# Weight chunks laid out in HBM in runs of 4 KB instead of 2 KB, in a four-layer trunk on eight cores

## The chip, the cores and the metric

The kernel runs on the eight cores of one Trainium2 chip. Each core works on its own sequence and its own 16 sample streams with the same weights, and no core waits for another. The metric is the device time of the slowest core in microseconds. A core has five engines with an instruction queue each: PE (matrix products), DVE and ACT (elementwise work), POOL and SP. All five can start DMA transfers, which 16 DMA engines carry out beside the compute.

## The reference

The reference is one inference step of a trunk of four layers, `x <- x + post_norm(mixer(pre_norm(x)))`, each with one input projection from 1024 to 6 x 512 columns and one output projection from 1024 to 1024. Cut to what matters here:

```python
def even_layer(x, ...):                 # layers 0 and 2
    z = jnp.einsum("btd,de->bte", rms_norm(x, pre_g), w_in)
    zb, zc, zh, ga, p, gb = jnp.split(z, 6, axis=-1)
    ya = zb * conv3(zc * zh) * silu(ga)                      # short gated convolution
    yb = scale * W_grp(mean_w(p) - p) * silu(gb)             # causal pooling, windows 2/4/8/16
    return x + rms_norm(concat(ya, yb) @ w_out, post_g)

def odd_layer(x, ...):                  # layers 1 and 3
    z = jnp.einsum("btd,de->bte", rms_norm(x, pre_g), w_in)
    u, v, gc, za, zb, gd = jnp.split(z, 6, axis=-1)
    yc = u * (tril(W_s) @ layer_norm(v) + b) * silu(gc)      # gating inside chunks of 128 rows
    yd = silu(layer_norm(dwconv31(za * sigmoid(zb)))) * silu(gd)
    return x + rms_norm(concat(yc, yd) @ w_out, post_g)
```

A core computes 2048 prompt rows and 128 sample rows, and also returns the new states of the convolutions and of the pooling.

## The kernel before

**Steps.** Each layer runs over nine steps: four of 256 prompt rows, one of the 128 sample rows, and four more of 256 prompt rows. The layers follow each other, so there are 36 steps. The order of every engine's instructions is written out by hand in one function per engine (`pe_program`, `act_program`, `dve_program`, `pool_program`, `sp_program`), and the functions meet in semaphores.

**Weights.** A layer's weights are eight chunks: six blocks of 512 columns of `w_in` (chunks 0 to 5) and two of `w_out` (6 and 7). A chunk has 1024 rows (eight k tiles of 128) by 512 columns, 2 MB of f32 in HBM. It is converted to bf16 by the transfer and lands as 1 MB in one of the 12 slots of `RING`, 128 partitions by 8 k tiles by 512. `load_chunk` (L1087 to L1096), on POOL's queue, starts one DMA for a chunk. The k tiles of a partition lie in HBM 128 rows apart, so a chunk is 1024 runs (128 partitions by 8 k tiles), each 2 KB where it is read and 1 KB where it is written. Chunks 0 to 7 are loaded at the kernel's start, without a wait. Two more come at each of the steps b = 1 and b = 2 of a layer, and four at the last step of a layer, each after the last use of the chunk that had the slot. There are 32 chunks, so layer 3 loads none of its own beyond those four at the end of layer 2.

**Who waits for a chunk.** In the first step of a layer PE waits for each chunk's semaphore before it uses it (L307, L319, L341). At the start of the kernel SP also waits for chunk 3 (L1280) before it loads the rows of step 1 (tiles 2 and 3), and for chunk 7 (L1283) before the next rows and the constants.

**Other transfers.** SP's queue loads the rows of x (`XT`, tiles of 128 rows by 4 KB; `x_load`, L1200 to L1206), stores them after a step (`x_store`, L1208 to L1216), and in odd layers makes the shifted copies of `XEB` into `BIG` that the 31-tap convolution reads (L1252 to L1257, four DMAs of 128 runs a step). PE's convolution (`conv`, L413) waits for these copies and for a free PSUM unit, and what follows it on PE's queue waits behind it. POOL also starts three other transfers that convert: `pool_w` (128 runs of 2 KB read, L1154) and the sample history `st_d` (128 runs of 7680 bytes read and 3840 written, L1185, once in each odd layer).

Of the kernel before, what the change touches and what calls it, by code (L numbers as in the profile page):

```python
# [39 lines left out]
NSLOT = 12  # L40
# [70 lines left out]
def emit(known):  # L111
# [3 lines left out]
    def din(name, shape):  # L115
        return nc.dram_tensor(name, shape, F32, kind="ExternalInput").ap()
# [9 lines left out]
    st_dn = din("st_dn", [2, 16, 30, 512])  # L126
    norm_pre = din("norm_pre", [4, 128, 1024])
    norm_post = din("norm_post", [4, 128, 1024])
    w_in = din("w_in", [4, 6, 8, 128, 512])
    w_out = din("w_out", [4, 2, 8, 128, 512])  # L130
    pool_w = din("pool_w", [2, 128, 512])
    sgu_w = din("sgu_w", [128, 1024])
    sgu_w8 = din("sgu_w8", [128, 64])
# [21 lines left out]
    def sb(name, shape, dt=F32):  # L155
        return es.enter_context(nc.sbuf_tensor(name, shape, dt))

    RING = sb("RING", [128, NSLOT, 8, 512], BF16)
# [72 lines left out]
    RINGS = [made["ring%d" % j] for j in range(NSLOT)]  # L231
# [854 lines left out]
    def pool_program(p):  # L1086
        def load_chunk(n):  # L1087
            if n >= 32:
                return
            l, c = n // 8, n % 8  # L1090
            if n >= NSLOT:
                old = steps[9 * ((n - NSLOT) // 8) + 8]
                name = PARTS[old.par][(n - NSLOT) % 8]
                p.wait_ge(*S.pp.at((old.si, name if name[0] != "o" else "out1")))
            src = (w_in[l, ORDER[l % 2][c]] if c < 6 else w_out[l, c - 6]).rearrange("k p f -> p k f")
            p.dma_start(out=RING[:, n % NSLOT, :, :], in_=src).then_inc(*RINGS[n % NSLOT].up(n, 16))  # L1096

        def pre(st):
            if st is None:
# [56 lines left out]
        for n in range(6):  # L1156
            load_chunk(n)
        pool_weights(0)
        for n in range(6, 8):
            load_chunk(n)  # L1160
        p.wait_ge(*S.setup.at("all"))
        pre(steps[0])
        for st in steps:
# [3 lines left out]
            if st.ends:  # L1167
                for c in range(4):
                    load_chunk(st.chunk0 + NSLOT + c)
# [154 lines left out]
def build_program():  # L1324
    _, known = emit(None)
    nc, _ = emit(known)
    return nc
# [76 lines left out]
```

## Time and profile before

| | |
|---|---|
| median of 3 runs (lowest to highest) | 1157.08 us (1155.68 to 1161.26) |
| profiled execution | 1154.02 us |
| its span on the slowest core (core 2) | 1152.9 us |
| spans of the other cores | 1141.6 to 1152.7 us |
| PE busy | 1083.9 us, 94% of the span |
| DVE, ACT, POOL busy | 61%, 39%, 16% |
| chunk DMAs: 24 of w_in, 8 of w_out | 1024 KB written each |

The page's first part gives each engine's busy time. Its third part lists the DMA queues by packets, written megabytes and the time their packets took; a packet here is one run. The queue q0 holds what POOL starts, q1 what SP starts, and q10 ACT's transposing DMAs. The fourth part follows the chain of work that ended last backwards from the end. The idle times of PE and what ended them are the view of waits.

### The profile page before, as it was taken

The page shows a single profiled execution, that of the slowest core. Times are in us where ns is not written, and L with a number is a line of the kernel's source. Part 1 is how long each engine was busy: PE and PEld are TensorE (multiplying, and loading weights), DVE is VectorE, ACT ScalarE, POOL GpSimd, SP SyncE. Part 2 cuts the span into 40 slices and gives each one's busy share as a digit, 9 for nine tenths or more (in the row PEclk, how much of TensorE's full clock was granted, in tenths as well). Part 3 has the DMA queues.
Part 4 walks back from the last instruction along what each step waited for, and adds up shares of the span by engine and source line. Part 5 has one row for each costly group of instructions (what it writes and reads, how often), then busy time and mean ns, then how long its engine had stood idle before and what let it go on. Part 6 is the DMA issues. An engine that isn't in the chain of part 4 may idle for free.

```text
span 1152.9 us, 27740 instructions; the slowest of 8 cores (1141.6 to 1152.9 us)
## 1 busy us (share of the span) xinstructions
PE 1083.9 (94%) x10803; PEld 840.7 (73%) x10840; DVE 704.9 (61%) x1040; ACT 453.6 (39%) x742; POOL 180.0 (16%) x340
## 2 busy tenths in 40 slices
PE   4499999999999998999999999999989999899996
PEld 3377778777677876777787877877767877677783
DVE  2367887777455554555577778777734556555545
ACT  2234343333344443443444434333334434443423
POOL 3002220112111111111201222111210111121101
PEclk9799999999999998999999999999999999999998
DMA  9968844336939847555693775334594444754321
GB/s 166 177 149 147 184 135 106 85 90 123 205 104 199 160 136 184 109 116 110 137 184 94 147 133 164 111 74 98 101 218 127 106 126 115 176 119 112 93 69 74
DMA packets 96641, 151.70 MB, mean 132 GB/s; under 512 B 32608, under 2 KB 66272, under 8 KB 96480
## 3 DMA queue, kind: packets, MB, share of 16 engines
q1 hardware_dynamic: 37312, 108.83, 33.2%
q0 software_dynamic: 33856, 34.80, 22.9%
q10 hardware_dynamic: 25344, 6.29, 3.6%
q8 instruction: 87, 1.43, 0.5%
q14 instruction: 42, 0.34, 0.1%
HBM read 115.57 MB, written 40.50 MB: 135 GB/s over the span
## 4 chain that ended last, share of the span: by engine, by line
PE 77%; DMA 11%; SPq 3%; issue 3%; DVE 2%; ACT 2%; POOL 1%; ACTq 1%; DVEq 0%; POOLq 0%
PE U L313 49%; PE U L343 15%; PE U L413 5%; DMA BIG<-XEB 4%; DMA RING<-w_in 3%; PE U L323 3%; SPq L1257 2%; PE HT L375 2%; DMA H<-HB 1%; DMA XT<-xp 1%; PE ML L444 1%; PE ML L423 1%; PE U L457 1%; DMA BIG<-sgu_ln_b 1%; PE U L399 1%
## 5 line engine op out<-in xcount | busy, mean ns | idle before, releaser
L313 PE MATMUL U<-H,RING 128*128 128x256 bf16 (+1 forms) x6336 | 680.6, 268 | 8.8 <-DMA RING<-w_in 5.5
L313 PEld LDWEIGHTS U<-H,RING 128*128 128x128 bf16 x6336 | 591.0, 98 | 79.6 <-issue 12.6
L343 PE MATMUL U<-RING,YB 128*128 128x512 bf16 x1038 | 230.1, 379 | 2.7 <-DVE YB L817 1.1
L343 PEld LDWEIGHTS U<-RING,YB 128*128 128x128 bf16 x1056 | 102.9, 98 | 123.4 <-issue 4.3
L1105 POOL TENSOR_SCALAR SM<-SM 128x2 f32<-128x2 f32 (+1 forms) x36 | 9.1, 252 | 573.5 <-ACT HB L537 573.5
L774 DVE SCALAR_TENSOR_TENSOR HB<-XT,SM,GPRE 128x1024 bf16<-128x1024 f32 x68 | 84.5, 1282 | 20.2 <-POOL SM L1108 13.6
L556 ACT ACTIVATE T<-U 128x1024 bf16<-128x1024 f32 x68 | 69.5, 1022 | 66.9 <-PE U L343 54.7
L787 DVE SCALAR_TENSOR_TENSOR XT<-U,SM,XT 128x1024 f32<-128x1024 f32 x68 | 87.3, 1284 | 13.5 <-DVE U L784 11.6
L784 DVE TENSOR_TENSOR U<-U,GPOST 128x1024 f32<-128x1024 f32 x68 | 83.4, 1227 | 9.2 <-ACT T L556 9.2
L413 PE MATMUL U<-BIG,WP 128*32 128x256 bf16 (+1 forms) x2304 | 69.7, 285 | 15.3 <-DMA BIG<-XEB 14.3
L413 PEld LDWEIGHTS U<-BIG,WP 128*32 128x32 bf16 x2304 | 62.7, 104 | 24.5 <-issue 22.4
L537 ACT ACTIVATE HB<-XT 128x1024 bf16<-128x1024 f32 x68 | 71.0, 1045 | 23.6 <-DMA XT<-xp 14.0
L930 DVE SCALAR_TENSOR_TENSOR T<-BIG,PAR,T 128x256 f32<-128x256 f32 (+1 forms) x144 | 56.5, 464 | 26.3 <-ACT T L647 26.3
L525 ACT ACTIVATE H<-HT 128x1024 bf16<-128x1024 bf16 x44 | 45.1, 1025 | 50.2 <-PE HT L375 50.2
L323 PE MATMUL U<-RING,H 128*128 128x512 bf16 x254 | 57.8, 379 | 2.5 <-DVE T L986 1.7
L691 ACT ACTIVATE T<-U 128x1024 f32<-128x1024 f32 (+1 forms) x18 | 17.6, 977 | 106.2 <-PE U L313 102.1
L980 DVE SCALAR_TENSOR_TENSOR XEB<-T,U 128x1024 bf16<-128x1024 f32 (+1 forms) x18 | 21.0, 1165 | 62.7 <-ACT T L691 62.7
L647 ACT ACTIVATE T<-BIG,PAR 128x256 f32<-128x256 f32 (+1 forms) x72 | 29.8, 485 | 73.3 <-DVE BIG L914 73.3
L375 PE MATMUL HT<-IDB,HB 128*128 128x128 bf16 x352 | 28.1, 225 | 28.4 <-DVE HB L774 26.2
L587 ACT ACTIVATE BIG<-U,PAR 128x256 f32<-128x256 f32 (+1 forms) x72 | 27.4, 463 | 54.8 <-PE U L413 45.9
L717 ACT ACTIVATE DVN<-U,SM 128x512 bf16<-128x512 f32 x32 | 23.2, 774 | 65.1 <-DVE SM L1003 65.1
L375 PEld LDWEIGHTS HT<-IDB,HB 128*128 128x128 bf16 x352 | 23.0, 100 | 35.0 <-issue 31.8
(97 smaller groups left out, 883.9 us busy)
## 6 DMA issues: line engine op xcount, KB each, us to landing
y_p<-XT SPq DMA_DIRECT2D x64, 512.0 KB, 4.1
RING<-w_in POOLq DMA_DIRECT2D x24, 1024.0 KB, 22.6
XT<-y_p SPq DMA_DIRECT2D x48, 512.0 KB, 5.8
BIG<-XEB SPq DMA_DIRECT2D x64, 287.0 KB, 5.4
XT<-xp SPq DMA_DIRECT2D x16, 512.0 KB, 6.6
RING<-w_out POOLq DMA_DIRECT2D x8, 1024.0 KB, 39.2
BIG<-XEB SPq DMA_DIRECT2D x8, 608.0 KB, 10.8
GPRE<-norm_pre SPq DMA_DIRECT2D x4, 512.0 KB, 8.6
```

Of the source, the lines that this page charges most:

```text
L313: ins = pe.matmul(u4(st, name)[:, g, :], lhsT=RING[:, slot(st, c), k, g * 128:(g + 1) * 128], rhs=H[:, st.si % 2, k, 0:st.n], start=(k == ...
L323: ins = pe.matmul(un(st, "v")[:, ti * 512:(ti + 1) * 512], lhsT=H[:, st.si % 2, k, ti * 128:(ti + 1) * 128], rhs=RING[:, slot(st, 3), k, : ...
L343: ins = pe.matmul(un(st, name)[:, hf * 512:(hf + 1) * 512], lhsT=y_in(st)[:, k, ti * 128:(ti + 1) * 128], rhs=RING[:, slot(st, 6 + hf), k, ...
L375: ins = pe.transpose(out=HT[:, k, :], in_=HB[:, ti, k * 128:(k + 1) * 128], identity=IDB[:, :])
L413: ins = pe.matmul(u4(st, "conv")[32 * j:32 * j + 32, J, :], lhsT=WP4[:, m_, q, :], rhs=rhs, start=(m_ == 0), stop=(m_ == 7), tile_position ...
L525: return a.activation(out=out, in_=in_, func=AF.Copy)
L537: a.activation(out=HB[:, ti, :], in_=XT[:, q % NX, :], func=AF.Square, scale=1.0 / 32.0, accum_out=MSP[:, ti:ti + 1]).then_inc(*S.msp.up(( ...
L556: a.activation(out=YSQ[:, :], in_=un(st, "out%d" % ti), func=AF.Square, scale=1.0 / 32.0, accum_out=MSO[:, ti:ti + 1]).then_inc(*S.mso.up( ...
L774: v.scalar_tensor_tensor(out=HB[:, ti, :], in0=XT[:, q % NX, :], scalar=RSP[:, ti:ti + 1], in1=GPRE[:, :], op0=ALU.mult, op1=ALU.mult).the ...
L784: v.tensor_tensor(out=o, in0=o, in1=GPOST[:, :], op=ALU.mult).then_inc(*S.og.up((st.si, ti)))
L787: v.scalar_tensor_tensor(out=x, in0=o, scalar=RSO[:, ti:ti + 1], in1=x, op0=ALU.mult, op1=ALU.add).then_inc(*S.xn.up((st.si, ti)))
L930: v.scalar_tensor_tensor(out=Y3[:, g, :], in0=SX[:, g, k * w:k * w + st.n], scalar=CAW[:, i, k, g:g + 1], in1=Y3[:, g, :], op0=ALU.mult, o ...
```

## The change

Only the layout of the weights in HBM and the access pattern of the chunk transfer change. On the host, two neighbouring k tiles of a chunk are laid side by side: a partition's rows of k tiles 0 and 1 form one run of 1024 numbers, 4 KB, then those of 2 and 3, and so on. The destination in `RING` is the same bytes, described as four runs of 1024 instead of eight of 512. A chunk's transfer is then 512 runs of 4 KB read and 2 KB written, in place of 1024 runs of 2 KB and 1 KB. The bytes read and written, the slots, the waits and every place in every queue stay as they were: the sequences of PE, DVE, ACT, POOL and SP are the same but for the shape of this one DMA (and line numbers, one higher behind it).

```diff
-    w_in = din("w_in", [4, 6, 8, 128, 512])
-    w_out = din("w_out", [4, 2, 8, 128, 512])
+    w_in = din("w_in", [4, 6, 4, 128, 1024])
+    w_out = din("w_out", [4, 2, 4, 128, 1024])
...
             src = (w_in[l, ORDER[l % 2][c]] if c < 6 else w_out[l, c - 6]).rearrange("k p f -> p k f")
-            p.dma_start(out=RING[:, n % NSLOT, :, :], in_=src).then_inc(*RINGS[n % NSLOT].up(n, 16))
+            dst = RING[:, n % NSLOT, :, :].rearrange("p (k two) f -> p k (two f)", two=2)
+            p.dma_start(out=dst, in_=src).then_inc(*RINGS[n % NSLOT].up(n, 16))
...
-        w_in=f(w_in.reshape(4, 8, 128, 6, 512).transpose(0, 3, 1, 2, 4)),
-        w_out=f(w_out.reshape(4, 8, 128, 2, 512).transpose(0, 3, 1, 2, 4)),
+        w_in=f(w_in.reshape(4, 4, 2, 128, 6, 512).transpose(0, 4, 1, 3, 2, 5).reshape(4, 6, 4, 128, 1024)),
+        w_out=f(w_out.reshape(4, 4, 2, 128, 2, 512).transpose(0, 4, 1, 3, 2, 5).reshape(4, 2, 4, 128, 1024)),
```

## Rows read from the trace of the kernel before

**Rows 1.** The page: busy us of each engine (share of the span) and instructions.

```profile
PE 1083.9 (94%) x10803; PEld 840.7 (73%) x10840; DVE 704.9 (61%) x1040; ACT 453.6 (39%) x742; POOL 180.0 (16%) x340
```

**Rows 2.** Waits of PE: us in total, times, longest.

```profile
PE HT L375 <- DVE HB L774: 26.2, 3, 13.8
PE U L413 <- DMA BIG<-XEB: 14.3, 6, 3.5
PE U L313 <- DMA RING<-w_in: 5.5, 3, 2.8
```

**Rows 3.** Timeline of PE, first step: start, us, what [idle before <-releaser].

```profile
31.41 5.01 PE L313 MATMUL U<-H,RING 128*128 128x256 bf16 x32 [2.78 <-DMA RING<-w_in]
38.93 3.65 PE L313 MATMUL U<-H,RING 128*128 128x256 bf16 x32 [2.52 <-DMA RING<-w_in]
53.80 1.01 PE L375 MATMUL HT<-IDB,HB 128*128 128x128 bf16 x8 [11.21 <-DVE HB L774]
```

**Rows 4.** Timeline of SP and ACT: step 1's rows of x.

```profile
38.71 1.07 SPq L1206 DMA_DIRECT2D XT<-xp  x2
...
49.74 1.06 ACT L537 ACTIVATE HB<-XT 128x1024 bf16<-128x1024 f32 x1 [0.84 <-DMA XT<-xp]
```

**Rows 5.** DMA queues, 15 to 40 us: GB/s in 40 slices; packets, MB, share.

```profile
GB/s 144 110 169 146 143 128 172 174 180 141 128 179 187 180 198 187 195 192 143 141 162 172 125 136 175 147 159 180 182 175 129 103 102 123 149 143 193 179 162 131
...
q0 software_dynamic: 3870, 3.90, 114.6%
```

**Rows 6.** DMA queues from 912 to 914 us, st_d alone.

```profile
q0 software_dynamic: 101, 0.39, 96.9%
```

**Rows 7.** DMA queues from 849 to 851 us, tiles of x beside chunks.

```profile
q1 hardware_dynamic: 103, 0.38, 64.4%
q0 software_dynamic: 107, 0.11, 34.4%
```

**Rows 8.** DMA queues from 304.6 to 312 us, the rest of the chunks.

```profile
q0 software_dynamic: 1091, 1.10, 103.8%
```

**Rows 9.** Timeline of SP and PE where layers 1 and 3 begin.

```profile
288.58 1.29 SPq L1206 DMA_DIRECT2D XT<-y_p  x2
292.95 3.00 SPq L1257 DMA_DIRECT2D BIG<-XEB  x4
...
306.71 5.36 PE L413 MATMUL U<-BIG,WP 128*32 128x256 bf16 x128 [2.57 <-DMA BIG<-XEB]
...
859.76 5.35 PE L413 MATMUL U<-BIG,WP 128*32 128x256 bf16 x128 [2.90 <-DMA BIG<-XEB]
```

**Rows 10.** Timeline of PE in step 12, and DMA queues from 403 to 409.5 us.

```profile
411.78 3.71 PE L413 MATMUL U<-BIG,WP 128*32 128x256 bf16 x128 [1.38 <-DMA BIG<-XEB]
...
q0 software_dynamic: 534, 0.52, 53.0%
q1 hardware_dynamic: 510, 1.03, 43.1%
```

**Rows 11.** Timeline of POOL and PE: pool_w's issue; chunk issues before layer 2.

```profile
6.97 0.60 POOL L1154 DMA_DIRECT2D PW<-pool_w  x1
...
565.86 1.86 POOL L1096 DMA_DIRECT2D RING<-w_in  x2
567.71 1.77 POOL L1096 DMA_DIRECT2D RING<-w_out  x2
569.55 0.19 POOL L1127 TENSOR_SCALAR SM<-MV 128x2 f32<-128x2 f32 x1
...
572.78 3.70 PE L413 MATMUL U<-BIG,WP 128*32 128x256 bf16 x128 [1.01 <-ACT DVN L717]
```

**Rows 12.** Timeline of ACT, DVE and PE in step 2, beside chunks 8 and 9.

```profile
108.56 1.06 ACT L537 ACTIVATE HB<-XT 128x1024 bf16<-128x1024 f32 x1 [0.24 <-DMA XT<-xp]
...
111.32 2.48 DVE L774 SCALAR_TENSOR_TENSOR HB<-XT,SM,GPRE 128x1024 bf16<-128x1024 f32 x2 [0.68 <-POOL SM L1108]
...
114.26 0.61 PE L375 MATMUL HT<-IDB,HB 128*128 128x128 bf16 x8
```

## The prediction

> **What bounds the kernel now.** The page's busy times come first: PE works 1083.9 us of a span of 1152.9, and the next engine, DVE, 61% of it [rows 1]. So a transfer matters only where PE waits for it. The view of PE's waits comes second, and its three largest entries all have to do with transfers [rows 2]: 26.2 us for the normalised rows HB at the kernel's start, 14.3 us in six waits for the shifted copies of XEB, 5.5 us in three waits for chunks. All waits for chunks lie in the first step. The chunks of layers 1 to 3 are there in time; what they can still do is hold up others, because they share the DMA engines. The timeline shows these places third: the start [rows 3, 4], the first convolutions of layers 1 and 3 [rows 9], step 12 [rows 10] and the last step of layer 1 [rows 11].
>
> **What a run costs.** Between 15 and 40 us the chunks have the DMA engines to themselves: 3870 packets, so 25 x 16 / 3870 = 103 ns of one engine each [rows 5]. A chunk gives each engine 1024 / 16 = 64 of them, 6.62 us. No run of 4 KB that is converted stands in this trace, but a longer one does: st_d's, 7680 bytes read and 3840 written, 101 packets in 2 us, 2 x 16 / 101 = 317 ns [rows 6]. On the line through both, (317 - 103) / (3840 - 1024) = 0.076 ns for a written byte, a run of 2048 written bytes costs 103 + 1024 x 0.076 = 181 ns. Two old runs cost 207. So the change saves 26 ns for each pair, 0.83 us for a chunk, which is 5.79 us then. The bounds: 169 ns (st_d's time by bytes, 317 x 2048 / 3840, no fixed cost at all) and 207 ns (nothing saved, where bytes and not runs set the rate). I take 181, the line through both measurements.
>
> **Who pays.** Where SP's transfers run beside a chunk, the queues take turns run by run: from 849 to 851 us, with tiles of x in runs of 4 KB, there are 103 packets of q1 and 107 of q0 [rows 7], and beside XEB's copies, runs of 2296 bytes, 510 and 534 [rows 10]. A turn of the chunk's queue is 103 ns now and 181 then. So every run of SP's that meets a chunk waits 78 ns longer, until the chunks are all in.
>
> The Trainium skill ("DMA: Bandwidth & Descriptors", Queues, rings and completion order) says that an engine goes round the queues by packets that hold several descriptors, and (SWDGE vs HWDGE vs iDMA) that a packet has preferably no more than 4096 bytes. By that rule a queue's turn would be a fixed amount of bytes, the old runs going several to a turn, and the longer run would take nothing from SP's transfers. The equal counts of rows 7 speak against it here; it is the first rival below.
>
> **The sum, place by place.**
>
> Start: chunk 3 ends the wait of PE at 38.93 and SP's at 38.71 [rows 3, 4]. It lands 4 x 0.83 = 3.3 us earlier. Then SP loads step 1's two tiles, 16 runs for each engine, beside chunks 4 to 7: 16 x 78 ns = 1.25 us longer than now. The second tile, which ACT waits for until 49.74, so comes 3.3 - 1.25 = 2.05 us earlier, and with it HB and PE's wait of 11.21 us at 53.80, which nothing else holds. The first step itself doesn't eat this. The first tiles of x and GPRE (24 runs an engine) meet chunk 0 and are delayed by at most 24 x 78 ns = 1.9 us, so the second unit ends by 28.6 + 1.9 = 30.5 instead of 31.41 - 2.78 = 28.6; the third takes 5.01 us at most and ends by 35.5, and chunk 3 comes at 38.93 - 3.3 = 35.6. From 53.8 us to the end of the layer PE has no wait for a transfer. **-2.05 us.** Bounds: 169 ns gives -4.84 + 1.05 = -3.8, 207 ns gives +1.65.
>
> First convolutions of layers 1 and 3: four chunks are issued at the end of the layer before. SP's queue has two tiles of x (16 runs an engine) and behind them XEB's copies (4 x 128 / 16 = 32 runs) in flight beside them, and PE waits for the last copy, 2.57 and 2.90 us [rows 9]. 48 turns x 78 ns = 3.74 us. The chunks must last that long: at 304.6, where XEB's copies end, 1091 / 16 = 68 old runs an engine are left [rows 8], and the stores, tiles and copies will have given the chunks 64 turns of double size, so they end about together; all the work ends 128 x 26 ns = 3.3 us before 312, at 308.7, and XEB's copies at 308.3. PE has nothing else to do there, as everything behind the convolution stands in its queue in order, so the wait grows by the whole: **2 x 3.74 = +7.5 us.** Bounds: at 169 ns the chunks end at 307.2, and the copies are only 2.6 us later (+5.2 for both); at 207 ns 48 x 103 = 4.96 each (+9.9).
>
> Step 12: PE waits 1.38 us for XEB's copies, and they share the engines with the last of chunks 18 and 19 (534 and 510 packets) [rows 10]. Here both end together, so what counts is the work in all: 64 pairs x 26 ns = 1.65 us less. The wait goes, **-1.4 us** (0 at 207 ns).
>
> Before layer 2: POOL issues four chunks, 0.91 us each, and then the variance's power (L1127) on which the convolution's last wait of 1.01 us hangs [rows 11]. pool_w's issue, 128 runs, takes 0.60 us, so 896 runs cost 0.31 us; 512 fewer save 0.18, four of them **-0.7 us** (0 if the issue doesn't follow the count).
>
> Elsewhere the cover holds. Chunks 8 to 11 and 24 to 27 run beside stores and loads of x. In step 2 the second tile, which ACT waits for until 108.56, would come 16 x 78 ns = 1.25 us later; its HB is ready at 111.32 + 1.24 = 112.6 and PE comes for it at 114.26 [rows 12], so 1.7 us of slack cover it. 0, up to +0.5 if that slack is used up at two or three such places.
>
> Sum: -2.05 + 7.5 - 1.4 - 0.7 = +3.3 us. The profiled execution took 1154.02 us, so 1157.3 for its like; the median of the runs shown is 3.06 us above it, and from the median the forecast is **1160.4 us**. With 169 ns the sum is -3.8 + 5.2 - 2.1 = -0.7 (1156.4), with 207 ns +1.65 + 9.9 - 0.7 = +10.9 (1168).
>
> **The rivals.**
>
> Turns by bytes: a longer run takes no more than two old ones did, SP's transfers lose nothing. Then the start gains 3.3 and the late convolutions are not later: -3.3 - 1.4 - 0.7 = -5.4, 1151.7 us; with 169 ns runs -4.84 - 2.1 = -6.9, 1150.1. For it: XEB's runs, 2296 bytes, and the chunks', 2048 read, are alike in bytes too, so the counts of rows 10 fit it as well. Against it: in rows 7 a run of 4096 bytes counts as much as the chunks' 2048.
>
> Nothing saved, turns kept: bytes set the rate at which two cores read the same memory, a 4 KB run takes 207 ns. It is the slower side: place, the convolutions of rows 9; price, 103 ns for each of 48 turns; it decides from about 190 ns a run on, where the sum passes 5.8 us. 1168 us. For it: all cores load the same chunks at the same time, and the rate of rows 5 falls to 102 GB/s in places. Against it: st_d's runs move 3840 / 317 = 12.1 bytes a ns and engine, the chunks' 1024 / 103 = 9.9, with all cores at it as well.
>
> Runs cut again: what writes the runs could split them at 2 KB, and nothing changes, 1157.1 us. Against it: st_d's packets in rows 6 carry 0.39 MB / 101 = 3.9 KB each.
>
> Neighbouring reads that collide: a partition's runs lie 256 KB apart now and 512 KB then. If these collided in the memory, all chunks would go at the slowest slice of rows 5, 102 GB/s: 10.3 us a chunk, 322 ns a run. Start 4 x 3.7 + 16 x 0.22 = +18.2, convolutions 2 x 48 x 0.22 = +21, step 12 32 x 0.22 = +7: near 1203 us. For it speaks only that the rate varies; against it that the next partition's run, 4 KB further, is read in between.
>
> The Trainium skill ("DMA: Bandwidth & Descriptors", Latency and other measured facts) reports that copies whose rows lie 512 KiB or more apart run slower than padded ones, 207 GB/s at 512 KiB. By that figure a chunk of 2 MB would take an estimated 10.1 us; no run here shows it so far.
>
> **How the numbers follow.** The forecast gets 0.50 (own range 1154 to 1166), turns by bytes 0.18, nothing saved 0.18, runs cut again 0.10, colliding reads 0.04. From no change this kernel's measurement can tell about 0.5%, 5.8 us: 1151.3 and 1162.9 are the limits. Faster: half of turns by bytes (0.09), the forecast's lower tail (0.05) and some of the others (0.02), 0.16. Slower: nothing saved (0.15), colliding reads (0.04), the upper tail (0.09), 0.28. The rest, 0.56, is no change. The range leaves out the colliding reads and half of each end: 1150 to 1169.
>
> **What would show it.** In the profile after: 512 runs of 2 KB a chunk on q0, with some 181 ns of an engine each in 15 to 40 us; PE's waits for chunks 2 and 3 ending some 2.5 and 3.3 us earlier; the wait at 53.80 ending some 2 us earlier; PE's waits for XEB at the first convolutions of layers 1 and 3 near 6.3 and 6.6 us; the wait in step 12 gone; chunk issues on POOL of 0.7 us. The forecast is wrong if the XEB waits at those two places don't grow (turns by bytes), if a chunk's time doesn't fall (bytes set the rate), or if PE finds a new wait for a transfer elsewhere.

## The result, and the profile after

The changed kernel takes 1160.03 us (median of 20 runs); the kernel before took 1155.59 us on the same chips (20 runs). The medians take in every run; the ratio goes by the fast runs alone, in which no die ran at a lower clock than the other. It is 1.0052, with a 95% interval of 1.0039 to 1.0065: some 6 us slower, a small loss, but clear of no change. The forecast was 1160.4 us in a range of 1150 to 1169, and no change, within 5.8 us, as the likeliest class. That the two times almost meet is partly luck: the median of the kernel before is 1.5 us lower over 20 runs than over the first three, from which the forecast started. A step of +3.3 us was forecast, and +6.0 was measured.

The page of the changed kernel shows the same picture as before, with half the packets on q0 (the line of the engines, and the queues; columns as in [rows 1], and packets, MB, share of 16 engines):

```profile
PE 1087.5 (94%) x10840; PEld 838.9 (72%) x10840; DVE 705.1 (61%) x1040; ACT 453.3 (39%) x742; POOL 174.8 (15%) x340
...
q1 hardware_dynamic: 37312, 108.83, 31.9%
q0 software_dynamic: 17472, 34.80, 20.6%
```

PE's waits, the view of [rows 2], on core 2 again:

```profile
PE HT L375 <- DVE HB L774: 27.1, 3, 14.8
PE U L413 <- DMA BIG<-XEB: 21.3, 7, 5.9
PE U L313 <- DMA RING<-w_in: 4.8, 2, 3.2
```

The wait for XEB's copies grew from 14.3 to 21.3 us, most of the 8.8 us by which this core's span grew (1152.9 to 1161.7); the other two moved by less than a microsecond. The two places are those of [rows 9]. In the timeline of PE they read:

```profile
310.88 5.72 PE L413 MATMUL U<-BIG,WP 128*32 128x256 bf16 x128 [5.28 <-DMA BIG<-XEB]
...
865.66 6.50 PE L413 MATMUL U<-BIG,WP 128*32 128x256 bf16 x128 [5.89 <-DMA BIG<-XEB]
```

Two things are to be seen: the waits in brackets (2.57 and 2.90 us before), and the durations, 5.72 and 6.50 us for the same 128 products that took 5.36 and 5.35. The second is the clock. A table by stretches (busy PE, granted clock PEclk, DMA share, GB/s; the third number from the end is the clock) shows it, of the kernel before first:

```profile
300.00:306.50 6.50, 4.14 (x20) 1.67 (x17) 2.23 (x3) 3.01 (x5) 1.78 (x4) 1.00 1.16 274
306.50:312.00 5.50, 5.29 (x129) 4.86 (x129) 4.83 (x5) 1.71 (x4) 1.50 (x4) 0.69 1.16 181
```

And of the changed kernel:

```profile
304.00:310.50 6.50, 1.60 (x8) 0.52 (x6) 4.22 (x5) 3.56 (x6) 2.44 (x7) 0.83 1.10 259
310.50:316.50 6.00, 5.62 (x128) 4.90 (x128) 3.31 (x3) 0.00 (x0) 0.42 (x1) 0.62 0.57 198
```

The clock has two levels, 2.4 GHz (1.00 here) and 1.2 GHz (0.50); a number between them is a mean over a stretch that saw both. Before, the clock was at its upper level up to the end of the wait and 0.69 in the stretch behind it. In a wait twice as long it has fallen within the wait already (0.83) and is 0.62 behind it. So a longer wait is paid twice.

**All kernels at the two places.** One core's wait varies from 0.7 to 3.5 us in the kernel before, so this table has the mean over the eight cores' timelines of one execution each: PE's wait for XEB's copies and the duration of the convolution's 128 products behind it, where layers 1 and 3 begin, and PE's waits in all for the causes that changed. A wait stands in the column of what ended it last, so where DVN ends it (e4 and e7) it is not in the columns of XEB's copies. Ratios are to the kernel before on the same chip.

| kernel | ratio (95%) | wait, products: layer 1 | layer 3 | XEB, all | DVN, all | w_out, all |
|---|---|---|---|---|---|---|
| before | 1 | 1.78, 4.32 | 2.42, 4.65 | 12.1 | 1.0 | 0 |
| changed, 4 KB | 1.0052 (1.0039 to 1.0065) | 5.73, 5.68 | 5.56, 5.60 | 19.5 | 0.5 | 0 |
| e1 pitch only | 0.9983 (0.9969 to 0.9997) | 2.19, 4.53 | 2.44, 4.53 | 12.9 | 1.0 | 0 |
| e2 4 KB at the start | 0.9996 (0.9981 to 1.0011) | 1.79, 4.31 | 2.39, 4.73 | 11.9 | 1.0 | 0 |
| e3 4 KB at two layer ends | 1.0071 (1.0055 to 1.0087) | 5.49, 5.87 | 4.70, 5.75 | 17.5 | 1.0 | 0 |
| e4 1 KB at two layer ends | 0.9989 (0.9975 to 1.0003) | 0.00, 4.07 | 0.15, 3.70 | 7.2 | 4.3 | 0 |
| e5 late w_out, 2 KB | 1.0008 (0.9992 to 1.0024) | 0, 3.71 | 0, 3.70 | 7.5 | 0 | 5.1 |
| e6 late w_out, 4 KB | 0.9960 (0.9947 to 0.9972) | 0, 3.70 | 0, 3.70 | 7.6 | 0 | 3.0 |
| e7 8 KB | 1.0110 (1.0094 to 1.0126) | 2.28, 5.79 | 2.15, 5.58 | 12.0 | 8.1 | 0 |
| e8 placed, 4 KB | 0.9920 (0.9894 to 0.9945) | 0, 3.71 | 0, 3.70 | 7.3 | 0 | 0.05 |
| e9 placed, 2 KB | 0.9971 (0.9948 to 0.9994) | 0, 3.70 | 0, 3.70 | 7.5 | 0.1 | 2.0 |

### The profile page after: what moved, and what is told of

Its sections match the earlier page's. It is cut to its first block, busy times and chain, and to the rows that moved or that the text cites. A ratio compares the mean times of both kernels' runs of the same rounds, so it can differ in the third digit from the quotient of the medians.

```text
span 1161.7 us, 27777 instructions; the slowest of 8 cores (1155.9 to 1161.7 us)
## 1 busy us (share of the span) xinstructions
PE 1087.5 (94%) x10840; PEld 838.9 (72%) x10840; DVE 705.1 (61%) x1040; ACT 453.3 (39%) x742; POOL 174.8 (15%) x340
## 4 chain that ended last, share of the span: by engine, by line
PE 76%; DMA 12%; SPq 3%; issue 3%; DVE 2%; ACT 2%; POOL 1%; ACTq 1%; DVEq 0%; POOLq 0%
PE U L313 49%; PE U L343 15%; DMA BIG<-XEB 5%; PE U L413 5%; DMA RING<-w_in 3%; PE U L323 3%; SPq L1258 2%; PE HT L375 2%; DMA H<-HB 1%; DMA XT<-xp 1%; PE ML L444 1%; DVE XEB L980 1%; PE ML L423 1%; PE U L457 1%; PE U L399 1%
## 5 line engine op out<-in xcount | busy, mean ns | idle before, releaser
L343 PE MATMUL U<-RING,YB 128*128 128x512 bf16 x1056 | 234.0, 379 | 1.5 <-DVE YB L817 1.1
L413 PE MATMUL U<-BIG,WP 128*32 128x256 bf16 (+1 forms) x2304 | 68.6, 281 | 21.7 <-DMA BIG<-XEB 21.3
L525 ACT ACTIVATE H<-HT 128x1024 bf16<-128x1024 bf16 x44 | 45.1, 1024 | 50.9 <-PE HT L375 50.9
L323 PE MATMUL U<-RING,H 128*128 128x512 bf16 x272 | 61.6, 379 | 1.3 <-DVE T L986 1.3
```

What stands on the lines that cost most here:

```text
L323: ins = pe.matmul(un(st, "v")[:, ti * 512:(ti + 1) * 512], lhsT=H[:, st.si % 2, k, ti * 128:(ti + 1) * 128], rhs=RING[:, slot(st, 3), k, : ...
L343: ins = pe.matmul(un(st, name)[:, hf * 512:(hf + 1) * 512], lhsT=y_in(st)[:, k, ti * 128:(ti + 1) * 128], rhs=RING[:, slot(st, 6 + hf), k, ...
L413: ins = pe.matmul(u4(st, "conv")[32 * j:32 * j + 32, J, :], lhsT=WP4[:, m_, q, :], rhs=rhs, start=(m_ == 0), stop=(m_ == 7), tile_position ...
L525: return a.activation(out=out, in_=in_, func=AF.Copy)
```

## The experiments

The theory is that of turns: the two queues take turns run by run, so a longer run of the chunks holds up each of SP's runs that meets it. Rivals are the addresses (reads 512 KB apart), the start, and a cost of the long run in itself.

**e1: the pitches of the new layout, runs of 2 KB.** Two chunks share a row of HBM, so a chunk's runs lie 4 KB and 512 KB apart:

```diff
-    w_in = din("w_in", [4, 6, 8, 128, 512])
-    w_out = din("w_out", [4, 2, 8, 128, 512])
+    w_in = din("w_in", [4, 3, 8, 128, 1024])
+    w_out = din("w_out", [4, 8, 128, 1024])
...
-            src = (w_in[l, ORDER[l % 2][c]] if c < 6 else w_out[l, c - 6]).rearrange("k p f -> p k f")
+            half = ORDER[l % 2][c] % 2 if c < 6 else c - 6
+            src = w_in[l, ORDER[l % 2][c] // 2] if c < 6 else w_out[l]
+            src = src[:, :, 512 * half:512 * half + 512].rearrange("k p f -> p k f")
...
```

> Runs stay at 2 KB, but two chunks share 4 MB of HBM so that neighbouring runs of a chunk lie 4 KB (partitions) and 512 KB (k tiles) apart, as in the changed kernel. Turns theory (a longer run of the chunks' queue holds each of SP's runs up longer, run by run): nothing but addresses changed, so the ratio to the kernel before is 1.000 within 0.002, PE's waits for XEB's copies at the first convolutions of layers 1 and 3 stay near 1.8 and 2.4 us (mean of eight cores), and chunks alone keep 103 ns a run. Rival, addresses (reads 512 KB apart collide and slow every transfer that meets them): 1.005 as in the changed kernel, with waits above 5 us.

Measured: 0.9983, waits of 2.19 and 2.44 us, and 3911 packets in 15 to 40 us (core 6) against the 3870 of [rows 5]. So these pitches cost nothing, and the rival of colliding reads is out.

The Trainium skill ("DMA: Bandwidth & Descriptors", Latency and other measured facts) reports 207 GB/s for copies with a row pitch of 512 KiB. Here the runs of one partition had that pitch, with the next partitions' runs in between, and no slower transfer was seen.

**e2 and e3: 4 KB for some chunks only.** Both keep runs of 2 KB for all chunks but those in `LONG`, whose HBM bytes alone are laid out in pairs:

```diff
+LONG = (0, 1, 2, 3, 4, 5, 6, 7)                   # e2
+LONG = (12, 13, 14, 15, 28, 29, 30, 31)           # e3
...
+            if n in LONG:
+                src = src.rearrange("(k two) p f -> k (two p f)", two=2).rearrange("k (p g) -> p k g", p=128)
+                dst = dst.rearrange("p (k two) f -> p k (two f)", two=2)
...
```

> Runs of 4 KB for chunks 0 to 7 alone, all others as before. Turns theory: the start changes as in the changed kernel (the turn of step 1's rows at PE some 0.3 us later on the mean of eight cores), the waits for XEB at layers 1 and 3 stay at 1.8 and 2.4 us; ratio 1.000 within 0.002. Rival, the start carries the loss (its small delay spreads into the layers): 1.003 or more, with XEB waits unchanged.

> Runs of 4 KB for chunks 12 to 15 and 28 to 31 alone, which run beside the first convolutions of layers 1 and 3; all others as before. Turns theory: both XEB waits grow as in the changed kernel, to some 5.7 and 5.6 us (+3.9 and +3.1), the start is that of before, the issue of chunks 20 to 23 stays 0.91 us each: some +6 to +7 us, ratio 1.005 to 1.006, all of the change's loss. Rivals: addresses or the start, 1.000 to 1.002.

Measured: e2 0.9996, e3 1.0071. The eight chunks at the two layer ends carry the whole loss, the eight at the start none, and no gain that can be told from nothing either. e3's timeline of PE (core 1) has the changed kernel's waits at both places:

```profile
310.79 5.39 PE L414 MATMUL U<-BIG,WP 128*32 128x256 bf16 x128 [6.26 <-DMA BIG<-XEB]
...
864.96 6.46 PE L414 MATMUL U<-BIG,WP 128*32 128x256 bf16 x128 [5.71 <-DMA BIG<-XEB]
```

**e4: runs of 1 KB at the same two places.** The other direction, with the layout in halves of a k tile:

```diff
+SHORT = (12, 13, 14, 15, 28, 29, 30, 31)
...
+            if n in SHORT:
+                src = src.rearrange("k p f -> (k p f)").rearrange("(k p f) -> p k f", k=16, p=128)
+                dst = dst.rearrange("p k (h f) -> p (k h) f", h=2)
...
```

> Runs of 1 KB read and 512 bytes written for chunks 12 to 15 and 28 to 31 alone, all others as before. Turns theory: a run takes 103 - 512 x 0.076 = 64 ns, 48 turns are 1.9 us shorter each, so the XEB waits of 1.8 and 2.4 us go to about 0 and 0.5; these chunks end some 5 to 6 us later, still in time for the units that need them: some -3.5 us, ratio 0.997. Rival, shares by bytes or a memory that is slowed by short reads: XEB waits unchanged or longer, ratio 1.000 to 1.003.

Measured: the XEB waits went, to 0.00 and 0.15 us, but the time did not follow: 0.9989, an interval that holds no change. How much earlier the copies came can't be read from a wait that is gone, so for the price of a turn this run is inconclusive. The timeline of PE (core 0) tells why the time stayed:

```profile
306.96 3.70 PE L414 MATMUL U<-BIG,WP 128*32 128x256 bf16 x128 [1.80 <-ACT DVN L718]
```

The convolution has a second gate. It needs the PSUM unit that ACT empties when it writes DVN, and that work hangs on the next step's tiles of x by way of POOL's powers. In the kernel before DVN ends at 304.87 us and the convolution starts at 305.72 (means of eight cores); in e4 DVN ends at 305.47 and it starts at 305.83. So PE waits as long as before ahead of layer 1's convolution, 1.80 us on the mean against 1.78, only for something else. Issuing a chunk of twice as many runs also keeps POOL longer. Its first two rows in e4 (core 0) are to be read against 1.85 and 1.78 us for two chunks of 2 KB runs in the kernel before; the third shows that this is not what makes DVN late here, as POOL then has nothing to do for 23.50 us, until the next step's rows are there:

```profile
272.34 2.39 POOL L1103 DMA_DIRECT2D RING<-w_in  x2
274.72 2.30 POOL L1103 DMA_DIRECT2D RING<-w_out  x2
...
302.45 0.19 POOL L1112 TENSOR_SCALAR SM<-SM 128x2 f32<-128x2 f32 x1 [23.50 <-ACT HB L538]
```

**e5 and e6: the two chunks of w_out issued in the next layer's first step,** with runs of 2 and of 4 KB:

```diff
             if st.ends:
-                for c in range(4):
+                for c in range(2):
                     load_chunk(st.chunk0 + NSLOT + c)
...
             post(st.prev, 1)
+            if st.begins and st.l:
+                load_chunk(st.chunk0 + 6)
+                load_chunk(st.chunk0 + 7)
```

> Runs of 2 KB as before, but at a layer's end only chunks 4 and 5 of the next layer are issued; its two chunks of w_out, which PE needs a step later, follow in the first step of the layer, behind the row scales on POOL's queue and so behind XEB's copies. Turns theory: two chunks (13 us from 273) are all in before SP's tiles and XEB's copies come, nothing meets them, and the waits of 1.8 and 2.4 us go; before layer 2 two issues fewer (1.8 us) stand ahead of the variance's power, so that wait of 1.0 us goes too: some -5 us, ratio 0.995. Rival, the collision only moves (the late chunks hold up the stores, tiles and copies of the next step as much): 1.000 or slower, with new waits for XEB or rows one step later.

> The changed kernel (runs of 4 KB) with the two chunks of w_out issued in the next layer's first step, as in the run beside it. Turns theory: with nothing of SP's beside the chunks the longer turn has no one to hold up, so this stands within 0.2% of its 2 KB twin, ratio 0.994 to 0.996, and the whole loss of the change is gone. Rivals by which the long run costs something besides turns (addresses, the start, the memory): 1.003 to 1.006 against its twin.

Measured: e5 1.0008, e6 0.9960. In both the waits for XEB at the two places are gone, and the products behind them run at full clock (3.70 us). But in layer 2 a new wait appears, in e5's timeline first (core 3), then in e6's (core 1):

```profile
634.47 6.11 PE L343 MATMUL U<-RING,YB 128*128 128x512 bf16 x14 [4.11 <-DMA RING<-w_out]
```

```profile
628.87 6.98 PE L343 MATMUL U<-RING,YB 128*128 128x512 bf16 x24 [4.05 <-DMA RING<-w_out]
```

It eats e5's gain: w_out's waits of 5.1 us stand against 4.6 fewer for XEB and 1.0 for DVN. So the expected 0.995 was missed by a wait that the edit itself made. e6 doesn't stand within 0.2% of its twin e5 (the same order of loads with runs of 2 KB) either; it is faster by 0.5%. So once the w_out chunks are moved away from SP's transfers, the longer run costs nothing; it gains. The start alone doesn't make this gain, as e2 shows; a part of it is the shorter wait for w_out, 3.0 us in place of 5.1.

**e7: runs of 8 KB for all chunks** (the edit against the changed kernel).

```diff
-    w_in = din("w_in", [4, 6, 4, 128, 1024])
+    w_in = din("w_in", [4, 6, 2, 128, 2048])
...
-            dst = RING[:, n % NSLOT, :, :].rearrange("p (k two) f -> p k (two f)", two=2)
+            dst = RING[:, n % NSLOT, :, :].rearrange("p (k four) f -> p k (four f)", four=4)
...
```

> Runs of 8 KB read and 4 KB written for all chunks (four k tiles side by side), the rest as in the changed kernel. At the start two readings: if runs set the rate, the line through the 2 KB run and st_d's gives 337 ns a run, 4.9 MB in 15 to 40 us; if bytes do (the changed kernel moved 4.08 MB there, 5% more than before), about 4.1 MB. At layers 1 and 3 a turn is 230 ns longer than at 2 KB, 11 us for 48 turns, but the chunks run out: with the stores and tiles ahead taking 32 turns of four tiles' bytes, they are in some microseconds before XEB's copies end, so turns theory with that bound expects the XEB waits between 3 and 7 us, not 11 to 13; ratio 1.003 to 1.008. Rival, no run-out (waits in proportion to the turn): 1.015 or more.

Measured: 1.0110, above the 1.003 to 1.008 expected and below the rival's 1.015. The chunks do run out ahead of the copies: between 310 and 312 us core 5 has 2 packets of q0 beside 303 of q1. But the stores and tiles of x ahead of the copies meet the long turns, and on five of the eight cores, at either place, the second gate comes last. That is why the columns of XEB's waits show only 2.3 and 2.2 us: ahead of the two convolutions PE waits 6.1 and 6.0 us in all, and where XEB's copies do come last (three cores at either place) 5.0 to 6.5. PE's timeline (core 5):

```profile
313.18 6.32 PE L413 MATMUL U<-BIG,WP 128*32 128x256 bf16 x128 [6.57 <-ACT DVN L717]
```

DVN ends at 312.07 us on the mean of eight cores, 7.2 us later than before, and the convolution starts at 312.55. The queues between 296 and 303 us (core 5) show even counts again:

```profile
q0 software_dynamic: 191, 0.72, 68.8%
q1 hardware_dynamic: 192, 0.72, 32.3%
```

**e8 and e9: the chunks moved out of the way.** For layers 1 and 3 the w_out chunks come late as in e5 and e6; before layer 2, where the late place made PE wait, all four are issued in the last step, two of them behind the variance's power instead of ahead of it:

```diff
             if st.ends:
-                for c in range(4):
+                for c in range(2):
                     load_chunk(st.chunk0 + NSLOT + c)
             if st.par == 1:
                 v_scale(st)
+                if st.ends:
+                    load_chunk(st.chunk0 + NSLOT + 2)
+                    load_chunk(st.chunk0 + NSLOT + 3)
...
+            if st.begins and st.par == 1:
+                load_chunk(st.chunk0 + 6)
+                load_chunk(st.chunk0 + 7)
```

> The changed kernel (runs of 4 KB) with the two chunks of w_out issued late for layers 1 and 3 alone, behind the row scales of the layer's first step; before layer 2 all four are issued in the last step, two of them behind the variance's power instead of ahead of it. Against the run that moved them for all layers (0.996, with a new wait of 3.0 us for w_out in layer 2) that wait goes and the waits for XEB stay away: some 3 us less, ratio 0.993 to 0.994 against the kernel before. Rival (the late chunks' gain came from layer 2's order, and w_out's wait hid another): no better than 0.996.

> The same placement with the runs of 2 KB of the kernel before. Against its late twin (1.001, with 5.1 us of waits for w_out) some 5 us less: ratio 0.996 to 0.997. Turns theory: with the collisions gone the 4 KB run is ahead of its 2 KB twin by the start (about 1 us) and the shorter transfers, 0.2 to 0.4%, the opposite sign of the change itself. Rival: the long run costs time in itself, and this twin is the faster.

Measured: e8 (4 KB) 0.9920, e9 (2 KB) 0.9971. e8 is faster than both kernels of this case, 1143.14 us against 1152.07 of the kernel before on the same chip. PE's timeline of e8 (core 4) has no wait at the three places, where layers 1, 2 and 3 begin:

```profile
305.00 3.70 PE L413 MATMUL U<-BIG,WP 128*32 128x256 bf16 x128
...
566.32 3.70 PE L413 MATMUL U<-BIG,WP 128*32 128x256 bf16 x128
...
849.60 3.70 PE L413 MATMUL U<-BIG,WP 128*32 128x256 bf16 x128
```

With the same placement the longer run is now the better one: over the runs that the ratios go by, the slowest core's span is 5.9 us shorter (1141.3 and 1147.2), the mean of the cores' spans 2.5 us (1139.2 and 1141.7). Why the cores also lie closer together with 4 KB stays open. The late chunks of e9 are not quite in time for the output product one step later, a wait that e8 doesn't have (0.05 us on the mean, 2.0 in e9; core 0 of e9):

```profile
336.91 7.03 PE L343 MATMUL U<-RING,YB 128*128 128x512 bf16 x24 [4.07 <-DMA RING<-w_out]
```

## Why the prediction was right or wrong

**Turns: right.** In the changed kernel XEB's copies stand beside chunks with about equal counts again (301 to 307 us; before, 510 and 534 [rows 10]):

```profile
q0 software_dynamic: 385, 0.76, 68.4%
q1 hardware_dynamic: 393, 0.82, 39.9%
```

So one run of the chunks goes for one of SP's also where the chunk's run has grown to 4 KB, and in e7 to 8 KB (191 and 192). In these two stretches the bytes written are about even too; the stretch of [rows 7], 849 to 851 us, where SP's runs are tiles of 4 KB, tells them apart in the changed kernel:

```profile
q0 software_dynamic: 73, 0.15, 56.8%
q1 hardware_dynamic: 71, 0.29, 45.6%
```

The counts are even and the bytes are not. With this and with the waits for XEB, which grew, the rival of turns by bytes is out, and runs cut again as well: the packets carry 0.76 MB / 385 = 2 KB.

The Trainium skill ("DMA: Bandwidth & Descriptors", Queues, rings and completion order) says that an engine drains a whole packet of several descriptors from one ring before it goes to the next. The counts here show one run for one; several for several would count the same, so they don't tell how many runs go together.

**First convolutions of layers 1 and 3: the mechanism and the wait right, a cost left out.** Forecast was +3.74 us of wait at each; measured in the changed kernel +3.95 and +3.14 (means of eight cores), in e3 +3.7 and +2.3. On core 2, from which the forecast was made, it is +2.7 and +3.0, to 5.28 and 5.89 us in place of 6.3 and 6.6. The price of a turn, 78 ns, came out where the queues meet: over the stretches of 2 us with even counts around the two places, on all cores, a pair of runs, one of each queue, took 172 ns beside XEB's copies before and 249 after (core 2 alone, in the 6 us behind 298 and 301: 186 and 247). That it fits is in part luck, as the run alone, from which it was worked out, grew by 92 ns (next paragraph). What the step left out is the clock behind the wait: the 128 products took 1.36 and 0.95 us longer. Together (3.95 + 1.36) + (3.14 + 0.95) = 9.4 us in place of 7.5. e3 makes only this part of the change: its waits and products come to +8.6 us at the two places, and it lost 0.71%, 8.2 us.

**What a run costs: wrong in size.** Forecast was 181 ns; the queues from 15 to 40 us, the view of [rows 5], show

```profile
q0 software_dynamic: 2047, 4.06, 108.0%
```

25 x 16 / 2047 = 195 ns, near the bound at which nothing is saved (207). The saving of a chunk is 32 x (207 - 195) = 0.38 us, not 0.83. The term went wrong where st_d's run, 2 us of one short transfer, stood for a stream of some 40 us. e7 shows the limit: runs of 8 KB move

```profile
q0 software_dynamic: 1071, 4.12, 102.1%
```

in the same 25 us, 4.12 MB where the line through both rows had 4.9. From 4 to 8 KB the length of a run changes the rate little (4.06 to 4.12 MB), less than from 2 to 4 (3.90 to 4.06): so it goes by the bytes and no longer by the runs, here 4.12 / 25 = 165 GB/s written and twice that read on this core. Whether the cores' common memory or each core's engines set it was not tried.

**Start: wrong.** Forecast was -2.05 us. In the changed kernel PE gets chunk 3 at 37.70 instead of 38.93 us and turns step 1's rows at 54.09 instead of 53.80 (core 2, against [rows 3]):

```profile
30.80 3.65 PE L313 MATMUL U<-H,RING 128*128 128x256 bf16 x32 [1.59 <-DMA RING<-w_in]
37.70 5.32 PE L313 MATMUL U<-H,RING 128*128 128x256 bf16 x32 [3.25 <-DMA RING<-w_in]
54.09 1.01 PE L375 MATMUL HT<-IDB,HB 128*128 128x128 bf16 x8 [11.07 <-DVE HB L774]
```

One execution is not enough for a microsecond, but there are six kernels with a 2 KB start (before, e1, e3, e4, e5, e9) and four with 4 KB (changed, e2, e6, e8): on their means chunk 3 comes at 38.4 and 37.2, and the turn at 53.3 and 53.0. So chunk 3 gains 1.2 us, four times 0.3 and not 0.83, and the tiles of x lose 0.9 (forecast 1.25). The failing part is the run's cost again, in what chunk 3 gains; -0.3 us is left. With 8 KB the tiles lose 3.9 us against 2 KB (18.9 from chunk 3 to the turn, 15.0 before), which is 16 turns of 245 ns.

**Step 12: wrong.** The wait was to go; on core 2 it is 1.82 us instead of 1.38, on the mean of eight cores 0.76 instead of 0.53. The step counted on less work in all, and there was hardly less, 12 ns for a pair of old runs and not 26. It also took core 2's wait for that of all cores, where only 0.53 us could be won. +0.2 in place of -1.4, which with 0 to 2.4 us on single cores is no difference.

**Before layer 2: right, a little smaller.** A chunk's issue went from 0.91 to 0.77 us (forecast 0.7), and the wait with it (POOL, then PE; before, [rows 11]):

```profile
570.16 1.58 POOL L1097 DMA_DIRECT2D RING<-w_in  x2
571.73 1.50 POOL L1097 DMA_DIRECT2D RING<-w_out  x2
...
576.53 3.70 PE L413 MATMUL U<-BIG,WP 128*32 128x256 bf16 x128 [0.46 <-ACT DVN L717]
```

-0.55 us, forecast -0.7.

**Elsewhere the cover holds: right** as far as PE shows no new wait of the kind. What was overlooked is that DVN, behind the tiles of x, is a second gate only 0.85 us ahead of the first, at layer 1; it did not bind in the changed kernel (306.74 us against a start at 310.10), but it took away what e4 gained, and it sets e7.

The terms as measured, 9.4 - 0.3 + 0.2 - 0.55, make +8.75 us; the timed difference is 6.0 (4.5 to 7.5 by the interval). The terms are read mostly from one profiled execution of each kernel, and these two lie further apart than the timed runs: 1154.02 and 1162.93 us, 8.9 apart, and the mean of their cores' spans 1146.9 and 1158.0, 11.1 apart. The profiled execution of the changed kernel was the longest but one of the twenty. So the terms are about the size of what they were read from; how the 6.0 us of the typical run divide among them no run shows.

## What to carry to other kernels

A longer run in a transfer that nobody waits for is not free: look in the timeline for what else is in flight beside it, and count that neighbour's runs times the difference of the turns. Add what the clock costs behind a longer wait. If the neighbour ends a wait, move the bulk transfer away first, and lengthen its runs then; here the same change of layout cost 0.5% in place and was ahead of its twin by about 0.5% once the collision was gone. Take the rate of a long stream from a long stream: the run's time worked out with one short transfer was too low by 7%.

## What the runs showed of the hardware

- POOL's time to start a converting transfer followed the number of runs: 0.60 us for 128, 0.74 for 256 (e7), 0.77 for 512, 0.91 for 1024, about 1.2 for 2048 (e4).
- Beside chunks in runs of 2, 4 and 8 KB read, one run of the chunks went for one of SP's, of 2 or 4 KB, in the stretches shown (103 and 107, 385 and 393, 73 and 71, 191 and 192). At 1 KB (e4) this isn't shown: 488 packets of q0 to 470 of q1 between 299 and 303 us on core 0, but 732 to 370 between 300 and 304 us on core 1.
- The clock that PE was granted fell within a wait of 5 us and was 0.62 on the mean of the 6 us behind it; behind a wait of 2.6 us it was 0.69. The 128 products took 3.70 us without a wait, and up to 6.52 behind one (e7).
